# x block 3 requested before block 4; block steps, own-token split, key splits and filter taps assigned to other units

## The chip, the cores and the metric

One Trainium2 chip, all eight cores, no traffic between cores. A core has TensorE (PE: matmuls; its weight loads are PEld), VectorE (DVE), ScalarE (ACT), GpSimd (POOL) and SyncE (SP, which here issues nearly all DMAs). The metric is device time in microseconds of the slowest core: 375.15 us, the median of three runs (374.72 to 375.42).

## The reference

One layer of a decoder in float32, for a prompt of 1024 tokens and eight short samples of 4 tokens:

```
xn = RMSNorm(x);  z = xn @ w_in -> q, k, v (12 heads each), GLU value, GLU gate, gates a, b
A: 3 groups of 4 heads, dilated windows (128,1), (512,4), (2048,16), RMSNorm of q and k per head,
   softmax outputs of the groups merged by their denominators, then 256 -> D
B: GLU -> causal depthwise conv of width 31 -> LayerNorm -> swish -> projection
h = sigmoid(a)*A + sigmoid(b)*B;  x = x + h @ w_out;  x = x + SwiGLU(RMSNorm(x))
```

Updated key/value windows and convolution states are outputs too.

## The kernel before

Each core owns 128 prompt tokens and one sample (4 tokens). Features lie on the 128 partitions; D = 1024 is 8 tiles. The core computes its own 132 tokens for everything, and the keys and values of all tokens before them again, since no core talks to another. Keys and values need accuracy, so weights and x are split there into a high part in fp32r and the rest (low part), and three products are summed; the other units multiply float32.

**Weights** come in chunks of 128x1024 (512 KB), numbered in the order of use, into ten buffers. Chunk n can be issued when the last unit that reads chunk n-10 is done. Chunks 0 to 15 are the GLU's, 16 to 21 q, 22 to 25 keys and values of group 0, 26 to 33 gate b, 34 to 37 and 38 to 41 groups 1 and 2, then gate a and the rest. SyncE issues them in this order from one list (L371 and on); whatever it has to wait for holds everything behind it. The x blocks are put into that list with waits of their own (L344 to L352): block 3 reuses the buffer of block 2 and waits until block 2 is split; block 4 reuses block 1's and waits until block 1 and the previous-token part are split.

**x in blocks.** The own tokens are block 0; blocks 1 to 4 are 224 tokens each, going back in time, each [128, 8, 224] (896 KB). For each one: squares on ScalarE (L711), a fold over the 8 tiles on VectorE (L895, three additions), the mean over partitions on TensorE (L446), reciprocal root on ScalarE (L704, L706), scaling in two halves on VectorE (L909), the high part on ScalarE (L722), the low part on VectorE (L919). Two further splits make contiguous copies: own tokens (ScalarE L728, VectorE L927) and the 128 tokens before them (L734, L931). Keys of group 1, second piece, need blocks up to 3; keys of group 2 need all.

**Units.** TensorE runs a list of units, each filling a PSUM bank out of four: 16 for the GLU (0 to 15), q (16 to 21), keys of group 0 (22, 23), values of group 0 (24 to 26), gate b (27 to 34), keys of group 1 (35 to 38), values (39 to 44), keys of group 2 (45 to 50), values (51 to 59), gate a (60 to 67), and the later matmuls. In names: U_Q = 16, U_K0 = 22, U_V0 = 24, U_GB = 27, U_K1 = 35, U_V1 = 39, U_K2 = 45, U_V2 = 51, U_GA = 60. A query or key unit is followed one unit later by a head mean on TensorE (L456), made from squares by ScalarE (L763), and then by the norm on VectorE (L940, L945), which frees the bank.

**Steps.** ScalarE and VectorE run through steps s. At step s each takes the result of unit s-1, ScalarE then the head root of unit s-2, and after this what the tables of the diff put at step s: on ScalarE in the order square, root, high part, key split (L700); on VectorE half of the taps, the head norm of unit s-2, key split low part (L889), fold, scaling, low part, the rest of the taps. TensorE does the x mean of X_MEAN[u] behind unit u. All are program order within their engine. `SPLIT_AT` says which of the 12 key and value chunks is split at which step, `taps_in(s)` how many of the 248 convolution taps (L953, L955; 128x128 each) run at step s; those left over run at step 59, followed by the sample's convolution and the fold for the LayerNorm mean, which TensorE (L533) waits for behind unit 59.

Of the kernel before, what the change touches and what calls it, by code (L numbers as in the profile page):

```python
# [6 lines left out]
F32 = mybir.dt.float32  # L7
F32R = mybir.dt.float32r
ALU = mybir.AluOpType
# [6 lines left out]
KT = D // P  # L16
SEQ = 1024
OWN = SEQ // CORES
# [50 lines left out]
KV0 = (Q0 + 6, Q0 + 18, Q0 + 22)  # L69
# [49 lines left out]
U_Q, U_K0, U_GB, U_GA, U_CO, U_ATT, U_OUT, U_FG, U_DOWN = (first(k) for k in ("q", "k", "gb", "ga", "co", "att", "out", "fg", "down"))  # L119
U_V0, U_K1 = AT_UNIT["v", (0, 0)], AT_UNIT["k", (1, 0, 0)]  # L120
U_V1, U_K2, U_V2 = AT_UNIT["v", (1, 0)], AT_UNIT["k", (2, 0, 0)], AT_UNIT["v", (2, 1)]


def norm_no(u):
# [1 line left out]

SPLIT_AT = {U_Q + 2: [0], U_Q + 4: [1], U_K0: [2], U_K0 + 1: [3], U_GB + 2: [4], U_GB + 3: [5], U_GB + 7: [6], U_K1 + 2: [7],
            U_V1 + 3: [8], U_K2: [9], U_K2 + 1: [10], U_K2 + 3: [11]}  # L130
X_SQUARE = {6: 1, U_Q + 2: 2, U_V0 + 2: 3, U_GB + 3: 4}
X_FOLD = {7: 1, U_Q + 3: 2, U_GB: 3, U_GB + 7: 4}
X_MEAN = {9: 1, U_Q + 5: 2, U_GB + 2: 3, U_K1: 4}
X_RSQRT = {10: 1, U_K0: 2, U_GB + 3: 3, U_K1 + 1: 4}
X_NORM = {9: (0, 0), 10: (0, 1), 12: (1, 0), 13: (1, 1), U_K0: (2, 0), U_K0 + 1: (2, 1), U_GB + 4: (3, 0), U_GB + 5: (3, 1),
          U_K1 + 1: (4, 0), U_K1 + 2: (4, 1)}
X_HI = {11: 0, 14: 1, U_V0: 2, U_GB + 6: 3, U_K1 + 3: 4}
X_LO = {11: 0, 15: 1, U_V0: 2, U_GB + 6: 3, U_K1 + 3: 4}

TAP_ORDER = [(k, tau) for half in range(2) for tau in range(CW) for k in range(4 * half, 4 * half + 4)]  # L140


def taps_in(s):

    for to, n in ((KT, 0), (12, 3), (U_Q, 1), (U_K0, 1), (U_V0, 3), (U_GB, 5), (U_K1, 1), (U_V1, 7), (U_K2, 8), (U_V2, 10)):
        if s < to:
            return n
    return 8


def build(nc, a):
# [51 lines left out]
    xn = perm("xn", [P, KT, OS])  # L203
# [60 lines left out]
    s_xoh, s_xo, s_xbh, s_xb = (sem(n) for n in ("s_xoh", "s_xo", "s_xbh", "s_xb"))  # L264
# [75 lines left out]
    @block.sync  # L340
    def _(sp):
        def load_x(i):
            if i == 2:

                sp.wait_ge(s_xw, KT)
                sp.wait_ge(s_xsq, 1)
            if i == 3:
                sp.wait_ge(s_xlo, 3)
            if i == 4:
                sp.wait_ge(s_xlo, 2)  # L350
                sp.wait_ge(s_xb, 1)
            sp.dma_start(xst[i][:, :, :], a[f"x{i}"]).then_inc(s_xst[i], 16)  # L352

        def load_chunk(n):
            if n >= NRAW:
                used(sp, n - NRAW)
            w = chunk_cols(n)
            sp.dma_start(raw[n % NRAW][:, 0:w], a["weights"][n, :, 0:w]).then_inc(s_raw[n % NRAW], 16)

        sp.dma_start(vec[:, :, :], a["vecs"]).then_inc(s_vec, 16)  # L360
        sp.dma_start(raw[0][:, 0:512], a["weights"][0, :, 0:512]).then_inc(s_half, 16)
        sp.dma_start(raw[0][:, 512:1024], a["weights"][0, :, 512:1024]).then_inc(s_raw[0], 16)
        sp.dma_start(allmean[:, :], a["allmean"]).then_inc(s_const, 16)
        for n in range(1, 4):
            load_chunk(n)
        sp.dma_start(us[:, :, :], a["state"]).then_inc(s_state, 16)

        def cache_copy(g, q, parts):
            keep = (WIN[g] - DS) * 2 * GW
            r = slice(q * keep // parts, (q + 1) * keep // parts)  # L370
            w = keep // parts // 4  # L371
            sp.dma_start(a[f"kvs{g}"][r].rearrange("(r w) -> r w", w=w), a[f"cache{g}"][2 * GW * DS:][r].rearrange("(r w) -> r w", w=w)).then_inc(s_cache, 16)

        for n in range(4, NCHUNK):
            load_chunk(n)
            if n == 10:
                for t, name in ((headmean, "headmean"), (ident, "ident"), (qkw, "qkw")):
                    sp.dma_start(t[:, :], a[name]).then_inc(s_qkw, 16)
            if n == 8:
                sp.dma_start(xres[:, :, :], a["x0"]).then_inc(s_res, 16)  # L380
            if n == 6:
                load_x(1)
            if n == 12:
                load_x(2)
            if n == GB0 + 3:
                load_x(4)
                sp.dma_start(mask[:, :], a["mask"]).then_inc(s_mask, 16)
            if n == KV0[0] + 11:
                load_x(3)
            if n == KV0[1] + 3:  # L390
                sp.wait_ge(s_ut, 1)
                sp.dma_start(a["utail"], ut[:, :, :, :]).then_inc(s_out, 16)
            if n == GA0 + 1:
                cache_copy(0, 0, 1)
                cache_copy(1, 0, 1)
            if GA0 + 1 < n <= GA0 + 8:
                cache_copy(2, n - GA0 - 2, 7)
            if n == GA0 + NRAW - 1:

                sp.wait_ge(s_unit, U_GA)  # L400
                sp.dma_start(smask[:, :], a["smask"]).then_inc(s_cached, 16)
                sp.dma_start(kcT[:, :, :], a["kcT"]).then_inc(s_cached, 16)
                sp.dma_start(vc[:, :, :], a["vc"]).then_inc(s_cached, 16)
                sp.wait_ge(s_kout, NG)
                sp.dma_start(a["keys"], kout[:, :, :, :]).then_inc(s_out, 16)
                freed(sp, U_GA - 1)
                for g in range(2):
                    sp.dma_start(a["values"][g], vblock(VB0[g] + len(VBLOCKS[g]) - 1)).then_inc(s_out, 16)
                sp.dma_start(a["values"][2].rearrange("(r m) w -> m r w", r=NR), vb2[P - OWN // NR:P, 1:8:2, :]).then_inc(s_out, 16)
                sp.dma_start(a["vnew"], vs[:, :, :]).then_inc(s_out, 16)  # L410
        for j in range(KT):
            freed(sp, U_DOWN + j)
            sp.dma_start(a["y"][:, j, :], xres[:, j, :]).then_inc(s_out, 16)
        sp.wait_ge(s_out, 16 * (1 + 1 + NG + 1 + KT))
        sp.wait_ge(s_cache, 16 * 9)
# [19 lines left out]
    def _(pe):  # L435
# [207 lines left out]


        pe.wait_ge(s_warm, 1)
        for _i in range(22):
            T.matmul(ps[:, 5, 0:P], conv[:, 0, 0:P], conv[:, 1, 0:P], start=True, stop=True)
        for u in range(NU):
            kind, i, chunks = UNITS[u]
# [10 lines left out]
            if u and UNITS[u - 1][0] in ("q", "k"):  # L660
                head_mean(u - 1)
            if u in X_MEAN:
                x_mean(X_MEAN[u])
            if u == U_GA - 1:
# [27 lines left out]
    def _(act):  # L692
# [101 lines left out]
        for s in range(NU + 2):  # L794
# [8 lines left out]
            if s >= 2 and s - 2 in NORMS:  # L803
                head_rsqrt(s - 2)
            if s in X_SQUARE:
                x_square(X_SQUARE[s])
            if s in X_RSQRT:
                if s < U_Q:
# [6 lines left out]
            if s == U_Q + 1:  # L815
                xb_hi()
            for i in SPLIT_AT.get(s, []):
                split_hi(i)
# [64 lines left out]
    def _(dve):  # L883
        V = nc.vector
# [29 lines left out]
        def x_lo(i):  # L914
            m = slice(*XM[i])
            dve.wait_ge(s_xhi, i + 1)
            if i:
                src = xst[i][:, :, :].rearrange("p k (r m) -> p k r m", r=NR)
                V.tensor_tensor(xlo[:, :, :, m], src, xhi[:, :, :, m].bitcast(F32), ALU.subtract).then_inc(s_xlo, 1)  # L919
            if i == 0:  # L920
                m = slice(M_OWN, MS - 1)
                dve.wait_ge(s_pad, 1)
                V.tensor_tensor(xlo[:, :, :, MS - 1], xn[:, :, OWN:OS], xhi[:, :, :, MS - 1].bitcast(F32), ALU.subtract)
                V.tensor_tensor(xlo[:, :, :, m], xn[:, :, 0:OWN].rearrange("p k (r m) -> p k r m", r=NR),
                                xhi[:, :, :, m].bitcast(F32), ALU.subtract).then_inc(s_xlo, 1)
                dve.wait_ge(s_xoh, 1)
                V.tensor_tensor(xol[:, :, :], xn[:, :, 0:OWN], xoh[:, :, :].bitcast(F32), ALU.subtract).then_inc(s_xo, 1)  # L927

        def xb_lo():
            dve.wait_ge(s_xbh, 1)  # L930
            V.tensor_tensor(xbl[:, :, :].rearrange("p k (r m) -> p k r m", r=NR), before(xst[1]),  # L931
                            xbh[:, :, :].rearrange("p k (r m) -> p k r m", r=NR).bitcast(F32), ALU.subtract).then_inc(s_xb, 1)
# [140 lines left out]
        for s in range(NU + 2):  # L1073
            if 1 <= s <= NU:
                take(s - 1)
            n = min(taps_in(s), len(TAP_ORDER) - taps_done)
# [3 lines left out]
            if s >= 2 and s - 2 in NORMS:  # L1080
                head_norm(s - 2)
            for i in SPLIT_AT.get(s, []):
                split_lo(i)
            if s in X_FOLD:
                x_fold(X_FOLD[s])
            if s in X_NORM:
                x_norm(*X_NORM[s])
            if s in X_LO:
                x_lo(X_LO[s])
            if s == U_Q + 2:  # L1090
                xb_lo()
            for _i in range(n - n // 2):
                tap(taps_done)
                taps_done += 1
            if s == U_GB + 1:
                dve.wait_ge(s_qblk0, 1)
                dve.drain()
                for hh in range(2):
                    r = slice(HD * hh, HD * hh + HD)
                    to = qblk[r, :, :, :]  # L1100
# [178 lines left out]
```

## Time and profile before

| | |
|---|---|
| median of the runs | 375.15 us |
| the profiled execution | 373.82 us |
| its span, slowest core (2) | 372.0 us |
| spans of cores 0 to 7 | 371.0, 369.7, 372.0, 370.6, 371.8, 368.4, 370.4, 369.9 us |
| granted TensorE clock, mean | 0.995; core 5 1.000 |
| PE, DVE, ACT busy | 361.0, 193.4, 108.4 us |
| HBM traffic over the span | 245 GB/s |

An engine's busy time excludes its waits. TensorE has work in nearly the whole span, so what counts is where it had none and at which clock it ran. Times below are counted from the start of the span of core 2.

### The profile page before, as it was taken

Reading aid. Unit: us, or ns where it says so; the run is one execution under the profiler, and the core shown is the slowest. Engines: PE = TensorE matmul, PEld = TensorE weight load, DVE = VectorE, ACT = ScalarE, POOL = GpSimd, SP = SyncE. Lnnn points to the kernel's source line nnn. Section 1 sums busy time; section 2 is a strip of 40 time slices with the busy share of each in tenths; the row PEclk is TensorE's granted clock in tenths of the full one; section 3 lists DMA queues with packets and bytes.
Section 4 is the critical chain, followed back from the end, with each engine's and each line's share of the span. In section 5 each row is a group of like instructions: output and inputs, shape, how many; then the busy total and the mean of one; then the engine's idle time right before and its main releaser. Section 6 shows DMA issues by size and latency. Waiting matters only on the chain.

```text
span 372.0 us, 7563 instructions; the slowest of 8 cores (368.4 to 372.0 us)
## 1 busy us (share of the span) xinstructions
PE 361.0 (97%) x3066; PEld 349.0 (94%) x3066; DVE 193.4 (52%) x548; ACT 108.4 (29%) x218; POOL 1.9 (1%) x11
## 2 busy tenths in 40 slices
PE   8999898999699999999999999999999999999997
PEld 7999888989699999999979898999999999999997
DVE  1337949978889999979765420543222222210000
ACT  2425367644434324331169142013010101100000
POOL 0000000000000000000000000000000000000000
PEclk9999999999999999999999999999999999999999
DMA  7999999769943057030089996789899999999950
GB/s 179 337 331 310 343 330 342 272 202 319 311 122 122 0 126 239 3 122 3 0 215 346 308 318 216 223 275 292 279 298 303 286 292 298 280 272 276 295 172 15
DMA packets 24313, 86.22 MB, mean 232 GB/s; under 512 B 2948, under 2 KB 5124, under 8 KB 23880
## 3 DMA queue, kind: packets, MB, share of 16 engines
q1 hardware_dynamic: 23992, 85.09, 73.2%
q10 hardware_dynamic: 288, 0.66, 0.9%
q8 instruction: 24, 0.39, 0.5%
q14 instruction: 9, 0.07, 0.1%
HBM read 84.14 MB, written 7.08 MB: 245 GB/s over the span
## 4 chain that ended last, share of the span: by engine, by line
PE 79%; DVE 8%; DMA 8%; ACT 2%; DVEq 1%; issue 1%; ACTq 1%
PE ps L526 51%; DMA raw<-weights 4%; PE ps L481 4%; PE ps L480 4%; PE ps L479 4%; PE ps L496 3%; PE ps L498 3%; PE ps L497 3%; DMA xg<-xg 2%; DVE wlo L889 2%; DVE xsq L895 2%; PE ps L456 2%; DVE xs L909 1%; DMA xs<-x 1%; PE ps L603 1%; PE ps L554 1%
## 5 line engine op out<-in xcount | busy, mean ns | idle before, releaser
L526 PE MATMUL ps<-nx,raw 128*128 128x132 f32 x704 | 79.5, 276 | 0.0
L526 PEld LDWEIGHTS ps<-nx,raw 128*128 128x128 f32 x704 | 79.4, 190 | 0.0
L955 DVE SCALAR_TENSOR_TENSOR conv<-ubuf,vec,conv 128x128 f32<-128x128 f32 x240 | 71.1, 348 | 4.9
L526 PE MATMUL ps<-xn,raw 128*128 128x132 f32 x352 | 41.9, 277 | 0.2 <-DVE qT L940 0.2
L526 PEld LDWEIGHTS ps<-xn,raw 128*128 128x128 f32 x352 | 40.6, 190 | 1.3 <-issue 0.8
L526 PE MATMUL ps<-ax,raw 128*128 128x132 f32 x352 | 39.8, 276 | 0.0
L526 PEld LDWEIGHTS ps<-ax,raw 128*128 128x128 f32 x352 | 39.7, 190 | 0.0
L526 PE MATMUL ps<-xw,raw 128*128 128x162 f32 x256 | 36.4, 301 | 1.6 <-DMA raw<-weights 1.6
L526 PEld LDWEIGHTS ps<-xw,raw 128*128 128x128 f32 x256 | 35.6, 189 | 2.2 <-issue 1.2
L479 PE MATMUL ps<-whi,xhi 128*128 128x256 f32 (+1 forms) x120 | 34.6, 289 | 0.0
L481 PE MATMUL ps<-whi,xlo 128*128 128x256 f32 (+1 forms) x120 | 33.7, 280 | 0.0
L480 PE MATMUL ps<-wlo,xhi 128*128 128x256 f32 (+1 forms) x120 | 33.7, 280 | 0.0
L496 PE MATMUL ps<-xhi,whi 128*128 128x344 f32 (+3 forms) x96 | 33.0, 344 | 0.0
L498 PE MATMUL ps<-xhi,wlo 128*128 128x344 f32 (+3 forms) x96 | 30.9, 322 | 0.0
L497 PE MATMUL ps<-xlo,whi 128*128 128x344 f32 (+3 forms) x96 | 30.9, 322 | 0.0
L1042 DVE SCALAR_TENSOR_TENSOR xres<-ps,xres 128x132 f32<-128x132 f32 x16 | 4.7, 296 | 44.2 <-PE ps L526 44.2
L776 ACT ACTIVATE sil<-sil 128x132 f32<-128x132 f32 x22 | 6.9, 313 | 67.4 <-DVEq L1051 67.3
L1054 DVE TENSOR_TENSOR zs<-ps,rs 128x132 f32<-128x132 f32 x22 | 6.5, 296 | 32.3 <-PE ps L526 32.3
L480 PEld LDWEIGHTS ps<-wlo,xhi 128*128 128x128 f32 (+1 forms) x120 | 20.1, 168 | 1.1
L479 PEld LDWEIGHTS ps<-whi,xhi 128*128 128x128 f32 (+1 forms) x120 | 20.1, 168 | 1.0
L481 PEld LDWEIGHTS ps<-whi,xlo 128*128 128x128 f32 (+1 forms) x120 | 20.1, 168 | 0.8
L496 PEld LDWEIGHTS ps<-xhi,whi 128*128 128x128 f32 x96 | 18.7, 194 | 0.8 <-DVE qT L940 0.2
(167 smaller groups left out, 436.9 us busy)
## 6 DMA issues: line engine op xcount, KB each, us to landing
raw<-weights SPq DMA_DIRECT2D x127, 512.0 KB, 6.3
kvs<-cache SPq DMA_DIRECT2D x7, 584.0 KB, 5.7
xs<-x SPq DMA_DIRECT2D x4, 896.0 KB, 12.4
raw<-weights SPq DMA_DIRECT2D x8, 384.0 KB, 5.2
kcT<-kcT SPq DMA_DIRECT2D x1, 1152.0 KB, 12.4
vc<-vc SPq DMA_DIRECT2D x1, 1152.0 KB, 15.5
kvs<-cache SPq DMA_DIRECT2D x1, 1016.0 KB, 10.6
xg<-xg ACTq DMA_DIRECT2D x2, 324.0 KB, 6.6
```

The costliest lines, as they stand in the source:

```text
L456: T.matmul(ps[:, 4 + q % 2, 0:w], headmean[:, :], sq[q % 2][:, 0:w], start=True, stop=True).then_inc(s_ksum, 1)
L479: T.matmul(out, th[:, k], hi, start=k == 0, stop=False)
L480: T.matmul(out, th[:, k], lo, start=False, stop=False)
L481: mm = T.matmul(out, tl[:, k], hi, start=False, stop=k == KT - 1)
L496: T.matmul(out, hi, xhi[:, k, :, m], start=k == 0, stop=False)
L497: T.matmul(out, hi, xlo[:, k, :, m], start=False, stop=False)
L498: mm = T.matmul(out, lo, xhi[:, k, :, m], start=False, stop=k == KT - 1)
L526: mm = T.matmul(bank(u), raw[n % NRAW][:, o:o + P], x[:, k, :], start=k == 0, stop=k == nk - 1)
L776: A.activation(sil[i % 2][:, :], sil[i % 2][:, :], ACT.Silu).then_inc(s_sil, 1)
L889: V.tensor_tensor(wlo[n % NRAW][:, :], raw[n % NRAW][:, :], whi[i % NW][:, :].bitcast(F32), ALU.subtract).then_inc(s_lo, 1)
L895: last = V.tensor_tensor(xsq[:, 0:n, :, m], xsq[:, 0:n, :, m], xsq[:, n:2 * n, :, m], ALU.add)
L955: V.scalar_tensor_tensor(dst, src, w, dst, ALU.mult, ALU.add)
```

## The change

It rewrites the tables: at which step each operation of a block stands, where two of the key splits, two of the gate-phase splits, the own-token low part and the previous-token low part stand, and how many taps run in which step. In SyncE's list block 3 is put behind chunk 29, and block 4 with the mask behind chunk 36. Two warm-up matmuls are added.

```diff
-SPLIT_AT = {U_Q + 2: [0], U_Q + 4: [1], U_K0: [2], U_K0 + 1: [3], U_GB + 2: [4], U_GB + 3: [5], U_GB + 7: [6], U_K1 + 2: [7],
+SPLIT_AT = {U_Q + 3: [0], U_Q + 5: [1], U_K0: [2], U_K0 + 1: [3], U_GB + 3: [4], U_GB + 4: [5], U_GB + 7: [6], U_K1 + 2: [7],
             U_V1 + 3: [8], U_K2: [9], U_K2 + 1: [10], U_K2 + 3: [11]}
-X_SQUARE = {6: 1, U_Q + 2: 2, U_V0 + 2: 3, U_GB + 3: 4}
-X_FOLD = {7: 1, U_Q + 3: 2, U_GB: 3, U_GB + 7: 4}
-X_MEAN = {9: 1, U_Q + 5: 2, U_GB + 2: 3, U_K1: 4}
-X_RSQRT = {10: 1, U_K0: 2, U_GB + 3: 3, U_K1 + 1: 4}
-X_NORM = {9: (0, 0), 10: (0, 1), 12: (1, 0), 13: (1, 1), U_K0: (2, 0), U_K0 + 1: (2, 1), U_GB + 4: (3, 0), U_GB + 5: (3, 1),
-          U_K1 + 1: (4, 0), U_K1 + 2: (4, 1)}
-X_HI = {11: 0, 14: 1, U_V0: 2, U_GB + 6: 3, U_K1 + 3: 4}
-X_LO = {11: 0, 15: 1, U_V0: 2, U_GB + 6: 3, U_K1 + 3: 4}
+X_SQUARE = {6: 1, 13: 2, U_V0 + 2: 3, U_K1: 4}
+X_FOLD = {7: 1, U_Q + 1: 2, U_GB: 3, U_K1 + 1: 4}
+X_MEAN = {9: 1, U_Q + 3: 2, U_GB + 2: 3, U_K1 + 2: 4}
+X_RSQRT = {10: 1, U_Q + 4: 2, U_GB + 3: 3, U_K1 + 3: 4}
+X_NORM = {9: (0, 0), 10: (0, 1), 13: (1, 0), 14: (1, 1), U_Q + 4: (2, 0), U_Q + 5: (2, 1), U_GB + 4: (3, 0), U_GB + 5: (3, 1),
+          U_V1: (4, 0), U_V1 + 1: (4, 1)}
+X_HI = {11: 0, 15: 1, U_K0 + 1: 2, U_GB + 6: 3, U_V1 + 2: 4}
+X_LO = {12: 0, U_Q: 1, U_K0 + 1: 2, U_GB + 6: 3, U_V1 + 2: 4}
...
-    for to, n in ((KT, 0), (12, 3), (U_Q, 1), (U_K0, 1), (U_V0, 3), (U_GB, 5), (U_K1, 1), (U_V1, 7), (U_K2, 8), (U_V2, 10)):
+    for to, n in ((KT, 0), (12, 2), (U_Q, 1), (U_K0, 1), (U_V0, 2), (U_GB, 5), (U_K1, 1), (U_V1, 7), (U_K2, 7), (U_V2, 10)):
         if s < to:
             return n
-    return 8
+    return 9
...
             if n == GB0 + 3:
+                load_x(3)
+            if n == KV0[1] + 2:
                 load_x(4)
                 sp.dma_start(mask[:, :], a["mask"]).then_inc(s_mask, 16)
-            if n == KV0[0] + 11:
-                load_x(3)
...
-        for _i in range(22):
+        for _i in range(24):
             T.matmul(ps[:, 5, 0:P], conv[:, 0, 0:P], conv[:, 1, 0:P], start=True, stop=True)
...
-                dve.wait_ge(s_xoh, 1)
-                V.tensor_tensor(xol[:, :, :], xn[:, :, 0:OWN], xoh[:, :, :].bitcast(F32), ALU.subtract).then_inc(s_xo, 1)
+
+        def xo_lo():
+            dve.wait_ge(s_xoh, 1)
+            V.tensor_tensor(xol[:, :, :], xn[:, :, 0:OWN], xoh[:, :, :].bitcast(F32), ALU.subtract).then_inc(s_xo, 1)
...
             if s == U_Q + 2:
+                xo_lo()
+            if s == U_K0:
                 xb_lo()
```

## Rows read from the trace of the kernel before

**Rows 1.** The page: busy time, share of the span, instructions.

```profile
PE 361.0 (97%) x3066; PEld 349.0 (94%) x3066; DVE 193.4 (52%) x548; ACT 108.4 (29%) x218; POOL 1.9 (1%) x11
```

**Rows 2.** Waits of TensorE: line, releaser, us in total, times, longest.

```profile
PE ps L446 <- DVE xsq L895: 3.6, 2, 3.0
PE ps L456 <- ACT sq L763: 1.5, 1, 1.5
...
PE ps L526 <- DVE qT L940: 0.2, 1, 0.2
```

**Rows 3.** Timeline of TensorE: start, length, instructions, idle before in brackets.

```profile
56.56 0.49 PE L456 MATMUL ps<-sq,headmean 128*128 128x132 f32 x2 [1.50 <-ACT sq L763]
...
83.86 0.65 PE L446 MATMUL ps<-xsq,allmean 128*128 128x224 f32 x2 [0.59 <-DVE xsq L895]
...
100.13 0.65 PE L446 MATMUL ps<-xsq,allmean 128*128 128x224 f32 x2 [2.98 <-DVE xsq L895]
```

**Rows 4.** Stretches: PE, PEld, DVE, ACT, POOL busy, granted clock, DMA share, GB/s.

```profile
55.00:60.00 5.00, 3.27 (x27) 3.02 (x27) 3.64 (x5) 4.33 (x11) 0.00 (x0) 1.00 1.03 350
...
100.00:105.00 5.00, 4.87 (x21) 4.88 (x22) 4.78 (x17) 0.84 (x2) 0.00 (x0) 0.66 0.29 68
```

**Rows 5.** The chain that ended last: start, length, piece.

```profile
105.99 0.54 PE ps L456 x2
110.16 0.55 PE ps L456 x2
...
114.45 0.54 PE ps L456 x2
...
184.77 0.23 PE ps L533 x2
```

**Rows 6.** Timeline of ScalarE at the first key split.

```profile
55.29 1.04 ACT L700 CAST whi<-raw 128x1024 fp32r<-128x1024 f32 x1 [1.67 <-DMA raw<-weights]
```

**Rows 7.** Timeline of VectorE.

```profile
56.36 1.23 DVE L889 TENSOR_TENSOR wlo<-raw,whi 128x1024 fp32r<-128x1024 f32 x1 [3.95 <-ACT whi L700]
...
68.38 1.22 DVE L889 TENSOR_TENSOR wlo<-raw,whi 128x1024 fp32r<-128x1024 f32 x1
69.51 1.53 DVE L909 SCALAR_TENSOR_TENSOR xs<-xs,vec,rsx 128x224 f32<-128x224 f32 x4
70.96 1.30 DVE L955 SCALAR_TENSOR_TENSOR conv<-ubuf,vec,conv 128x128 f32<-128x128 f32 x4
...
72.81 2.03 DVE L919 TENSOR_TENSOR xlo<-xs,xhi 128x1792 fp32r<-128x1792 f32 x1
...
81.55 2.26 DVE L895 TENSOR_TENSOR xsq<-xsq 128x896 f32<-128x896 f32 x3 [2.41 <-ACT xsq L711]
```

**Rows 8.** Timeline of SyncE's DMA issues.

```profile
58.80 0.33 SPq L352 DMA_DIRECT2D xs<-x  x1
...
59.66 9.26 SPq L358 DMA_DIRECT2D raw<-weights  x4
74.86 0.33 SPq L352 DMA_DIRECT2D xs<-x  x1
77.91 3.93 SPq L358 DMA_DIRECT2D raw<-weights  x4
```

**Rows 9.** DMAs issued in 59.0:59.9 (two), 74:75: count, KB, us to landing.

```profile
xs<-x SPq DMA_DIRECT2D x1, 896.0 KB, 9.4
raw<-weights SPq DMA_DIRECT2D x1, 512.0 KB, 12.1
...
xs<-x SPq DMA_DIRECT2D x1, 896.0 KB, 4.9
```

**Rows 10.** Timeline of VectorE at the end of the taps.

```profile
163.23 0.57 DVE L945 SCALAR_TENSOR_TENSOR kT<-ps,qkw,rs 128x344 f32<-128x344 f32 x1 [0.41 <-ACT rs L706]
163.72 14.91 DVE L955 SCALAR_TENSOR_TENSOR conv<-ubuf,vec,conv 128x128 f32<-128x128 f32 x49
...
182.12 0.80 DVE L971 TENSOR_TENSOR lsq<-lsq 128x264 f32<-128x264 f32 x2
```

## The prediction

> **What bounds the kernel now.** I read five things, in this order: busy time of each engine, what TensorE waited for, TensorE's own timeline around those waits, the two engines that had caused them, and the sync queue with its landings. TensorE is busy 361.0 of 372.0 us [rows 1], so a gain can only be idle time or slow clock on TensorE, some 11 us in all. The waits that name another engine's work are few: 3.6 us for VectorE's fold of squares, 1.5 us for ScalarE's square of a query tile, 0.2 us for VectorE's query norm [rows 2]. The timeline puts them at three places [rows 3]. At 55.06 to 56.56 the head mean of q2 waits; at 83.27 to 83.86 the mean of block 3 waits; at 97.15 to 100.13 the mean of block 4 waits. The last one also costs clock: the granted clock is 0.66 of full in 100 to 105, that is partly its lower level (1.2 of 2.4 GHz), after it was at full speed in 55 to 60 in spite of the idle 1.50 us there [rows 4]. Its price is in the chain: between the small matmuls that bracket them, the key unit after the wait (36, 328 columns) takes 105.99 - 100.78 = 5.21 us, and the later unit 38 of the same width 114.45 - 110.71 = 3.74 us [rows 3, 5]. Difference 1.47 us.
>
> Why each wait: ScalarE stood before the first key split until chunk 22 had landed at 55.29 (1.67 us of idleness put down to the DMA [rows 6]), with the square of q2 queued behind it in program order. VectorE had no squares of block 3 until 81.55, having idled 2.41 us [rows 7], because x block 3 was asked for only at 74.86 [rows 8], when block 2 had been split (72.81 and 2.05 [rows 7]). And fold 4 was done only as TensorE went on at 100.13 [rows 3]: it is at step 34, in line behind block 3's last subtraction and a key split, while TensorE needs it right behind unit 35.
>
> **The change part by part.** The profiled execution took 373.82 us for a slowest span of 372.0; the median of the runs shown is 375.15. I form a difference in the profiled execution and take it off both.
>
> *1. Key split 0 from step 18 to 19, split 1 from 20 to 21.* At step 19 ScalarE first squares q2 and then waits for the chunk, so q2's head mean is not held. q3's square now stands behind the split: it is free at 55.29 + 1.04 + 0.3 = 56.6, and TensorE, through with q3 at 55.06, does one head mean (0.3), the moved x mean (0.5) and q4 first. A unit of this kind takes 1.8 us: from 84.4 to 97.15 there are five gate units and key unit 35 of 3.7 [rows 3, 5]. So it gets there at 57.6. Gain: 1.50 us [rows 3], and the 0.23 us for the query norm behind it, together 1.73. Key unit 22 comes behind q5, so past 59.5; its split is done at 56.36 + 1.2 = 57.6 [rows 7].
>
> *2. Block 2 earlier.* Square at step 13 instead of 18, fold 17 for 19, mean 19 for 21, reciprocal root 20 for 22, scaling 20 and 21 for 22 and 23, both splits 23 for 24. Each instruction stays as long as it was; the order alone changes. The earlier square needs block 2 in place at about 40.5; an estimate of its landing: it is issued ten chunks ahead of chunk 22, which landed at 55.29 [rows 6], and at 350 GB/s [rows 4] a chunk is 1.5 to 1.6 us, so at 39 to 40. VectorE's line from its first key split (start 56.36, set by the chunk, not by the steps) to block 2's last subtraction now holds: 4 key splits of 1.13 (68.38 to 69.51), 2 half scalings of 1.45 (69.51 to 70.96), the previous-token subtraction (128x1024, so also 1.13), 6 taps of 0.30, 4 query norms of 0.3 [rows 7, 10]: 4.5 + 2.9 + 1.1 + 1.8 + 1.2 = 11.5, that is 67.9. Key split 3 is the last of these; in the kernel before it ended at 69.51, and the value unit that needs it comes 1.73 earlier now, as it does, so no new wait. Block 2's subtraction adds 2.05: 70.0 instead of 74.86.
>
> *3. x block 3 asked for behind chunk 29.* The sync queue is at this point before 58.80 (block 4's place now [rows 8]) and stands there until 70.0. Everything behind it stands too: chunks 30 to 33, today issued from 59.66 [rows 8]. The first is needed by unit 31, at 81.5 + 0.5 + 1.8 = 83.8. The queue is empty by then, so block 3 lands as it does today, 4.9 us later [rows 9]: 74.9. Chunks at 350 GB/s [rows 4] are 1.5 to 1.6 us each: 76.5 to 81.3 for 30 to 33, no wait. Chunk 34 is issued when unit 26 is done, 77.91 - 1.73 = 76.2 [rows 8], and lands behind them at 82.9, chunk 35 at 84.5, 36 at 86.
>
> Then block 3: square 76.6, fold 78.8 (2.2), so its mean, due on TensorE at 83.27 - 1.73 = 81.5, no longer waits: gain 0.59 [rows 3]. From here the weights set the pace, since ScalarE's key splits 4 and 5 keep their steps: split 4 waits for chunk 34, 83.9, VectorE 85.0; split 5 85.5 and 86.7; scalings 88.1 and 89.9 with a tap between; ScalarE's copy 1.7, 91.6; subtraction 93.6. Key unit 36 needs it when unit 35 is through, 97.15 - 2.32 = 94.8. It holds with 1.2 to spare.
>
> *4. Block 4 later.* Asked for behind chunk 36 (about 78), together with the mask; both land by 90 in the backlog. Square at 35 (about 93), fold at 36, mean behind unit 37, scaling at 39 and 40, splits at 41. Fold: 93.6, then 0.3 + 0.3 for the taps of steps 33 and 34, 1.2 key split 6, 7 and 3 taps (3.0), fold 2.2: 100.6; the mean is due when unit 37 is through, 94.8 + 3.74 + 0.6 + 3.7 = 102.8. So the wait of 2.98 goes [rows 3], and with it the 1.47 of clock. The group 2 keys need block 4 split at unit 45, with unit 38 and six value units still between; its subtraction is some 18 us behind the fold on VectorE's line.
>
> Sum for the front: 1.73 + 0.59 + 2.98 + 1.47 = 6.77 us.
>
> *5. Taps moved to the end.* The 248 taps are now spread 8, 4, 6, 4, 15, 8, 28, 42, 60, and the rest at 9 a step. Behind the last key norm (step 52) there are 60 instead of 49. The row has 14.91 us for 49, 0.304 each [rows 10]: +3.34 us. This tail hangs on the last key norm, which waits on ScalarE today (idle 0.41 [rows 10]), so it begins 6.77 us earlier, as TensorE does. Today the tail ends at 182.92 and TensorE reaches the LayerNorm mean at 184.77 [rows 5, 10]: 1.85 us of cover. 3.34 - 1.85 = 1.49 us of a new wait of TensorE. VectorE must also be at that norm in time: from 93.6 it has 145 taps (44.1), 6 key splits (6.8), fold, 2 scalings and block 4's subtraction (7.1), 9 key norms of 0.5 (4.5), together 62.5, that is 156.1, against 163.23 - 6.77 = 156.5. It is just in time; what it is late by adds to the wait.
>
> *6. The rest.* The own-token low part leaves step 11 for 18, where VectorE idled before (3.95 us ahead of the key split [rows 7]); its consumer is unit 25, past 69. Two more warm-up matmuls are bounded by nothing and by 0.6 us (four passes of 0.16, the start of unit 0 being set by its weights); I take nothing, being nearest to that wait.
>
> Result: 6.77 - 1.49 = 5.3 us. 373.82 becomes 368.5, and the median 375.15 becomes **369.9 us**.
>
> Weighed against a page: the trace has block 4 issued at 58.80 with mask and chunk right behind it, and they land in order, 9.4 us after its issue against 12.1 after 59.66 [rows 8, 9]. The Trainium skill, page "DMA: Bandwidth & Descriptors", section "Queues, rings and completion order", says that completion on one issuing engine's rings is not first in, first out. By it block 3 need not land ahead of the chunks issued behind it; what that would cost is rival B. The trace so far speaks for order.
>
> **The rivals.**
> A. *The line of block 3 is late.* The spare 1.2 us before unit 36 and 0.4 us before the last key norm rest on landings. With chunks at 2 us instead of 1.6, chunk 35 comes 2.4 us later and unit 36 waits about 1.2; what VectorE loses goes into the tail as well. For it: the queue stands idle some 5 us up to 70.0. Against it: 350 GB/s in a full stretch [rows 4]. 2 to 3 us of the gain gone: 372.3.
> B. *Block 3 shares the rings with chunks 30 to 33.* It then lands when all 3.0 MB are in: 8.6 us at 350 GB/s, and the 2.3 us by which a lone block (4.9 us) exceeds its own 0.92 MB at that rate, so at 80.9. Square 82.6, fold 84.8; the mean due at 81.5 waits 3.3 us, longer than the wait that lowered the clock [rows 3, 4]. Net 5.3 - 3.3 = 2.0, with the clock 0.5: 373.2 to 374.6.
> C. *The tail isn't a wait.* If VectorE runs its taps in free places that I counted as full, the whole front stays: 375.15 - 6.8 = 368.4. Against it: tap order is fixed and the tail has no idle time in it [rows 10].
> D. *Slower.* The tail's 1.49 us is paid whatever the front gives, at the LayerNorm mean. It decides as soon as less than 1.5 us of the front arrives; if VectorE, full from 56 to 178 us, hands every gain back, the time is 375.15 + 1.5 = 376.6. For it: VectorE's margins of 0.4 and 1.2 us. Against it: it idled 3.95, 2.41 and more before 97 [rows 7].
> E. *The request doesn't come earlier* (block 2 is split no sooner than today): then its subtraction comes up to 4.9 us later, 98.5, and unit 36 waits up to 3.7 of the 5.3: 370 to 373.5, about 372.
>
> **How the numbers follow.** Forecast 0.57 (369.2 to 371.0 its own range), A 0.17, B 0.07, C 0.08, D 0.06, E 0.05. 368.3 to 373.2 leaves out D, most of B and a strip below C, a little under 2 in 10 with half of A's upper part. A measurement of this kernel tells 0.2% (0.75 us) from no change. Slower than that is D, 0.05; within it is what remains of D and B's upper end, 0.04; faster 0.91.
>
> **What would show it.** Right: no wait of q2's head mean; block 3 asked for near 70 and landed by 75; no idle TensorE near 97 and the granted clock full in 95 to 105; a new wait of about 1.5 us of the LayerNorm mean (L533) for VectorE's fold near 178; VectorE's tail of taps as one piece of 60. Wrong: a wait of L446 or of a key unit for VectorE's low part above 1 us, block 3 landing with the chunks, a key norm that is late because of VectorE, or a tail wait above 3 us. A wait of unit 31 for weights would refute part 3.

## The result, and the profile of the changed kernel

| | before | changed |
|---|---|---|
| median of 21 runs | 374.98 us | 373.30 us |
| ratio | | 0.9959, 95% interval 0.9945 to 0.9973 |
| the profiled execution | 373.82 us | 374.86 us |
| spans of its cores 0 to 7 | 368.4 to 372.0 us | 365.8, 371.2, 370.1, 370.0, 366.7, 373.0, 368.3, 371.6 us |

By the ratio the change is worth 1.5 us (0.41%), where 5.3 were forecast. The profiled execution lies 1.6 us above the median. What it shows first is the spread: three cores (0, 4, 6) finish at 365.8 to 368.3, close to the 366.7 that the prediction's sum gives for a span, and five do not. The time is that of the slowest core.

In many executions, whatever the kernel, some cores had a lowered clock over the whole span, so ratios leave such executions out, and beside them I give the mean span of the undisturbed cores (mean granted clock 0.97 or more) over all runs of a kernel, against the same for the kernel before on the same chip. By this measure the changed kernel is at 368.9 here and in a second set of runs (changed_again), the kernel before at 370.9 to 372.4.

Waits of TensorE on core 5, the slowest (columns as in [rows 2]):

```profile
PE ps L496 <- ACT gates L757: 3.0, 1, 3.0
PE ps L533 <- DVE lsq L973: 1.6, 1, 1.6
...
PE ps L479 <- DVE wlo L889: 0.4, 1, 0.4
```

The waits of [rows 2] are gone on this core; on core 1, 1.0 us of the one at L456 is left. The second line is the forecast wait at the LayerNorm mean. The first is new, and was not forecast at this size. It is at key unit 36, on TensorE's timeline of core 5:

```profile
98.12 0.61 PE L496 MATMUL ps<-xhi,whi 128*128 128x328 f32 x1 [3.04 <-ACT gates L757]
```

The stretches of core 5, which answer to [rows 4]:

```profile
95.00:100.00 5.00, 1.96 (x8) 1.91 (x8) 3.92 (x5) 4.16 (x6) 0.00 (x0) 0.73 1.01 363
100.00:105.00 5.00, 5.00 (x22) 4.90 (x20) 4.70 (x14) 0.28 (x1) 0.00 (x0) 0.59 1.11 283
```

And its chain, which answers to [rows 5]:

```profile
104.68 0.54 PE ps L456 x2
...
109.41 0.38 PE ps L446 x2
...
113.51 0.54 PE ps L456 x2
```

Unit 36 took 104.68 - 98.12 = 6.56 us, unit 38 of the same width 113.51 - 109.79 = 3.72, which is 2.84 less. Against unit 36 itself on cores 0, 4 and 6, where it ran at full clock (3.82 us on TensorE's timeline, 6.40 on core 5), it is 2.58. So this one wait cost 3.04 us of idle time and 2.6 to 2.8 us of lowered clock. The same place cost 2.98 and 1.47 in the kernel before: on this core nothing of it was gained. The waits on cores 1, 2, 3 and 7 are 2.1 to 2.7 us, with 1.2 to 1.5 us of clock behind each.

**Who held unit 36.** The profile names ScalarE's copy of a gate tile. VectorE's timeline of core 5 says otherwise:

```profile
88.11 1.23 DVE L889 TENSOR_TENSOR wlo<-raw,whi 128x1024 fp32r<-128x1024 f32 x1 [4.78 <-ACT whi L700]
...
95.99 2.03 DVE L919 TENSOR_TENSOR xlo<-xs,xhi 128x1792 fp32r<-128x1792 f32 x1 [1.50 <-ACT xhi L722]
```

Block 3's low part ends at 98.02, and TensorE goes on at 98.12. It was forecast for 93.6. The gate copy that the profile names ended at 97.25. The line above tells why it is late: VectorE idled 4.78 us in front of key split 4, behind which the scaling of block 3 stands. ScalarE, same core:

```profile
77.69 1.71 ACT L711 ACTIVATE xsq<-xs 128x1792 f32<-128x1792 f32 x1 [3.41 <-DMA xs<-x]
...
87.04 1.04 ACT L700 CAST whi<-raw 128x1024 fp32r<-128x1024 f32 x1 [3.64 <-DMA raw<-weights]
```

SyncE's issues on core 5 (block 3, chunks 30 to 36, block 4), then how long block 3 and chunk 34 (issued at 76.70) took to land:

```profile
70.84 0.33 SPq L352 DMA_DIRECT2D xs<-x  x1
71.21 7.62 SPq L358 DMA_DIRECT2D raw<-weights  x7
78.93 0.57 SPq L352 DMA_DIRECT2D xs<-x  x1
```

```profile
xs<-x SPq DMA_DIRECT2D x1, 896.0 KB, 6.8
...
raw<-weights SPq DMA_DIRECT2D x1, 512.0 KB, 10.3
```

Block 3 landed after 6.8 us (4.9 in [rows 9]), at 77.6. The chunks that had stood behind its wait came after it, five of them in the 9.4 us up to 87.0: 1.87 us each, not 1.5 to 1.6. Chunk 34 was the last of the five. Core 0 of the same execution, where block 3 took 4.4 us, had no wait at unit 36. ScalarE there:

```profile
73.39 1.71 ACT L711 ACTIVATE xsq<-xs 128x1792 f32<-128x1792 f32 x1 [1.01 <-DMA xs<-x]
...
81.48 1.04 ACT L700 CAST whi<-raw 128x1024 fp32r<-128x1024 f32 x1
```

Its key split 4 is 5.6 us earlier than on core 5 and waits for no weights. On the three cores that finish early block 3 took 4.4 to 4.5 us, on the five others 6.4 to 7.0.

Theory (queue): by standing behind chunk 29, block 3's wait holds chunks 30 to 33 although they could go out sooner (by 65.2 to 67.6 in x3_behind_33_again below); they are moved in one burst after block 3, push chunk 34 back, and by the order of steps hold block 3's own scaling. Rivals: the memory is slow at that moment whatever the list says; or unit 36 really waits for ScalarE's gate copy.

### The profile page after: what moved, and what is told of

Its sections match the earlier page's. It is cut to its first block, busy times and chain, and to the rows that moved or that the text cites. A ratio compares the mean times of both kernels' runs of the same rounds, so it can differ in the third digit from the quotient of the medians.

```text
span 373.0 us, 7571 instructions; the slowest of 8 cores (365.8 to 373.0 us)
## 1 busy us (share of the span) xinstructions
PE 362.1 (97%) x3070; PEld 350.4 (94%) x3070; DVE 193.2 (52%) x548; ACT 107.8 (29%) x218; POOL 3.6 (1%) x11
## 4 chain that ended last, share of the span: by engine, by line
PE 75%; DVE 10%; DMA 9%; DVEq 2%; issue 2%; ACT 1%; ACTq 1%
PE ps L526 51%; DMA raw<-weights 7%; DVE conv L957 4%; PE ps L496 3%; PE ps L498 3%; PE ps L497 3%; PE ps L479 2%; PE ps L481 2%; PE ps L480 2%; DMA xg<-xg 2%; PE ps L456 2%; DVEq L952 2%; DVE xs L909 1%; DVE wlo L889 1%; PE ps L603 1%
## 5 line engine op out<-in xcount | busy, mean ns | idle before, releaser
L496 PE MATMUL ps<-xhi,whi 128*128 128x344 f32 (+3 forms) x96 | 33.3, 347 | 3.0 <-ACT gates L757 3.0
L776 ACT ACTIVATE sil<-sil 128x132 f32<-128x132 f32 x22 | 6.9, 313 | 67.4 <-DVEq L1053 67.3
L496 PEld LDWEIGHTS ps<-xhi,whi 128*128 128x128 f32 x96 | 19.2, 200 | 3.8 <-ACT gates L757 3.3
```

The costliest lines, as they stand in the source:

```text
L496: T.matmul(out, hi, xhi[:, k, :, m], start=k == 0, stop=False)
L776: A.activation(sil[i % 2][:, :], sil[i % 2][:, :], ACT.Silu).then_inc(s_sil, 1)
```

## Experiments

**1. Block 3 behind chunk 33.** One line of the changed kernel:

```diff
-            if n == GB0 + 3:
+            if n == KV0[0] + 11:
                 load_x(3)
```

> The changed kernel with one line of the sync queue's list moved: block 3 is asked for behind chunk 33 (its old place) instead of behind chunk 29, so chunks 30 to 33 no longer stand behind its wait; the request itself still goes out when block 2 is split, near 70 us. Theory (queue): in the changed kernel chunks 30 to 35 come in one burst behind block 3, chunk 34 lands 10 us after its issue and holds key split 4, and by the order of steps the scaling of block 3 behind it. Here block 3 should land 4.5 to 5.5 us after its issue, chunk 34 within 6 us of its issue (near 82), key split 4 should wait for weights under 1 us, no core should idle before unit 36, no core's clock should be lowered there, and the time should be 369 to 370.5 us. Rival (memory): the rate at that moment is low because all cores ask at once, whatever stands in the list; then chunk 34 still takes 8 us or more and unit 36 still waits 2 to 3 us: 372.5 to 374. Rival (gates): unit 36 waits for ScalarE's copy of a gate tile, as the profile names it; then only a change of ScalarE's order helps and the wait stays 2 to 3 us.

Measured: the spans of two undisturbed cores 364.7 and 365.0 us in the profile, no wait at L496 on any core; the mean of undisturbed cores 365.5 against 370.9, and one execution of 368.74 us with all eight cores undisturbed. Only the two undisturbed cores count for the wait, since the other cores of changed_again have none either. A second run gives a time.

> The changed kernel with block 3 asked for behind chunk 33, once more, for a time against the kernel before on a chip where the cores are undisturbed. Theory (queue): no wait before unit 36 on any core, the LayerNorm mean waits 1.4 to 1.6 us, 368.5 to 369.5 us, ratio 0.983 to 0.986 to the kernel before. Rival (memory): 372 us or more with waits of 2 us before unit 36 on several cores.

Measured: 369.81 us, ratio 0.9824 (0.9797 to 0.9851); the mean of undisturbed cores 366.6 against 372.4. No core waits at L496. All eight cores lie within 365.6 to 367.4, all at clock 1.000. The slowest, core 3: first its issues (block 3; chunks 34 to 36), then the landings of block 3 and chunk 34, then ScalarE.

```profile
71.16 0.33 SPq L352 DMA_DIRECT2D xs<-x  x1
77.00 2.13 SPq L358 DMA_DIRECT2D raw<-weights  x3
```

```profile
xs<-x SPq DMA_DIRECT2D x1, 896.0 KB, 5.3
raw<-weights SPq DMA_DIRECT2D x1, 512.0 KB, 6.1
```

```profile
76.51 1.70 ACT L711 ACTIVATE xsq<-xs 128x1792 f32<-128x1792 f32 x1 [1.91 <-DMA xs<-x]
...
83.59 1.03 ACT L700 CAST whi<-raw 128x1024 fp32r<-128x1024 f32 x1
```

Block 3 is asked for no earlier than in the changed kernel. Chunk 34 lands at 83.1 instead of 87.0, and key split 4 waits for no weights. The queue theory holds. The memory rival is right in one thing: block 3 still took 5.2 to 6.9 us over the eight cores, where it had taken 4.4 to 4.9 on all eight in the kernel before. But that alone held nobody. Why it takes longer is open. The gates rival falls: ScalarE's order is unchanged and the wait is gone.

**2. Key splits 4, 5 and 6 later**, the list as changed. This frees block 3's scaling from the late chunks instead of making the chunks early.

```diff
-U_GB + 3: [4], U_GB + 4: [5], U_GB + 7: [6],
+U_GB + 6: [4], U_GB + 7: [5], U_K1: [6],
```

> The changed kernel with key splits 4, 5 and 6 at steps 33, 34 and 35 instead of 30, 31 and 34, so that the scaling of block 3 no longer stands behind chunks 34 and 35 in ScalarE's and VectorE's order; the sync queue's list as in the changed kernel. Theory (queue, through the order of steps): chunk 34 still lands 9 to 10 us after its issue, but block 3's low part ends 3 us or more earlier (near 92 on the slow cores), unit 36 waits under 1 us and the time is 369.5 to 371. Rival (memory alone): block 3's own late landing (6.5 to 7 us) is what holds it; then the low part comes at most 1 us earlier and the time stays within 1 us of the changed kernel. Rival (gates): wait unchanged.

Measured: in the profiled execution all cores at 365.6 to 367.2, 368.99 us, clock 1.000; the mean of undisturbed cores 366.6 against 370.9. Unit 36 (328 columns) waits on no core. In its place unit 35 (320 columns), which reads the first of the key chunks split later, waits 0.6 us on each of the eight, and the clock stays at 1.00. TensorE on core 5:

```profile
91.09 0.39 PE L496 MATMUL ps<-xhi,whi 128*128 128x320 f32 x1 [0.64 <-ACT gates L757]
```

Core 5, VectorE: the scaling now runs ahead of the key split.

```profile
84.15 1.53 DVE L909 SCALAR_TENSOR_TENSOR xs<-xs,vec,rsx 128x224 f32<-128x224 f32 x4
...
90.86 2.02 DVE L919 TENSOR_TENSOR xlo<-xs,xhi 128x1792 fp32r<-128x1792 f32 x1
```

So both links of the chain are shown: lateness of the chunks (experiment 1) and the step order through which it reaches block 3 (this one). Taking away either suffices. Here block 3 landed in 4.4 to 4.5 us on four cores and in 6.6 to 6.8 on the others, and its low part ended 23.0 to 23.1 us after its request on all eight, which again tells that its own landing did not decide.

**3. The whole list as before**, all else as changed: block 4 and mask behind chunk 29, block 3 behind chunk 33.

> The changed kernel with the whole list of the sync queue as before: block 4 and mask behind chunk 29, block 3 behind chunk 33. All steps and taps as changed. This takes away the order of requests for which the change is named, and keeps the rest. Theory (queue): block 4 now goes out when the previous-token part is split, near 67 us, with mask and chunks 30 to 33 behind it, and block 3 near 70.5 behind 3.4 MB; it lands near 80 to 82, its mean waits 2 to 4 us and unit 36 may wait as well: 372 to 376 us, slower than x3_behind_33. Rival (the order of the two blocks makes no difference, since what matters is when block 2 is split): as x3_behind_33, 368.5 to 369.5.

Measured: 381.41 us, ratio 1.0124 (1.0103 to 1.0146), slower than the kernel before and 11.6 us over x3_behind_33_again. Waits of TensorE and ScalarE's square of block 3 on core 0:

```profile
PE ps L446 <- DVE xsq L895: 8.7, 1, 8.7
```

```profile
87.24 1.70 ACT L711 ACTIVATE xsq<-xs 128x1792 f32<-128x1792 f32 x1 [12.45 <-DMA xs<-x]
```

The mean of block 3 waits 3.7 to 8.7 us over the eight cores. The direction was expected, the size was not (2 to 4 us of wait, 372 to 376 us). On core 0 block 3 was asked for at 71.6 and came at 87.2, behind block 4, mask and four chunks, asked for from 67.4. So the order of the two blocks matters a lot once the steps are moved. Of the three lists tried with these steps the best has block 3 ahead of block 4 and behind the chunks that are free to go.

**4. The new list in the kernel before**, steps and taps as before.

> The kernel before with only the list of the sync queue changed (block 3 behind chunk 29, block 4 and mask behind chunk 36), steps and taps as before. Theory: block 3 goes out near 74.9 as before, now ahead of chunks 30 to 33, which stand behind its wait; block 4 goes out near 80 and lands near 92, while ScalarE's square of block 4 stands at step 30, so ScalarE holds all gate copies until then and TensorE runs out of banks: 8 to 12 us slower, 383 to 387. Rival (a late block 4 is hidden, the order of requests alone is worth its gain): within 1 us of the kernel before or faster.

Measured: two executions at 387.0 and 389.5 us, ratio 1.0357 (1.0285 to 1.0428); mean of undisturbed cores 382.9 against 371.2. Core 4, waits of TensorE:

```profile
PE ps L526 <- ACT gates L757: 7.3, 2, 6.6
PE ps L446 <- DVE xsq L895: 6.1, 2, 4.4
```

ScalarE on the same core, key split 4 and the square of block 4:

```profile
90.57 1.04 ACT L700 CAST whi<-raw 128x1024 fp32r<-128x1024 f32 x1 [6.91 <-DMA raw<-weights]
...
96.82 1.70 ACT L711 ACTIVATE xsq<-xs 128x1792 f32<-128x1792 f32 x1 [5.03 <-DMA xs<-x]
```

As expected: with ScalarE's square of block 4 at step 30, a late block 4 stops the gate copies and TensorE runs out of banks. The list and the steps of block 4 belong together. The late chunk behind block 3's burst shows here too, in the 6.91 us before key split 4.

**5. Taps as before.** The table of taps put back, once with block 3 behind chunk 33, once in the changed kernel, each in two sets.

```diff
-(12, 2), ... (U_V0, 2), ... (U_K2, 7), (U_V2, 10)):  ...  return 9
+(12, 3), ... (U_V0, 3), ... (U_K2, 8), (U_V2, 10)):  ...  return 8
```

> As x3_behind_33, and the taps spread as in the kernel before (11 more of them ahead of the last key norm, 49 behind it). Theory: the wait of the LayerNorm mean for VectorE's fold (1.6 to 2.0 us in the changed kernel) goes or falls under 0.4 us, if the 11 taps find room in VectorE's idle time before; time 1.3 to 1.8 us under x3_behind_33, so 367.5 to 369. Rival: VectorE is full between block 3 and the last key norm, the 11 taps make that norm late by as much and the wait stays: same time as x3_behind_33.

> Block 3 asked for behind chunk 33 and the taps spread as in the kernel before, once more, for a time. Theory: 1.0 to 1.6 us under x3_behind_33_again (367.2 to 368.3), no wait of the LayerNorm mean for VectorE. Rival (VectorE full before the last key norm): same time as x3_behind_33_again.

> The changed kernel with the taps spread as in the kernel before, all else as changed. Prices the moved taps alone. Theory: 1.3 to 1.8 us faster than the changed kernel (near 371.7), with the wait of unit 36 as it was (2 to 3 us on most cores), since taps do not stand between block 3's steps there. Rival (VectorE full): no difference within 0.5 us.

> The changed kernel with the taps spread as before (list of the sync queue as changed), once more for a time. Prices the moved taps. Theory: 1.0 to 1.6 us under changed_again, unit 36 waiting as there. Rival: VectorE full, no difference.

Measured, with block 3 behind chunk 33: 368.6 us, ratio 0.979 (0.9768 to 0.9812), 1.2 us under the new spread in the same set; mean of undisturbed cores 1.7 and 1.5 us lower in the two sets. With the list as changed: mean 366.8 in both sets against 368.9, and two executions at 370.42 and 371.33 us beside one of the changed kernel at 374.55 and 373.8 to 375.64 for the kernel before. The wait of L533 is gone in all of them, while unit 36 still waits where the list is as changed: 2.2 and 2.3 us on two of the four undisturbed cores of the first profile, 1.2 to 2.9 on seven of the eight cores of the second. VectorE's tail, changed kernel (core 5), which answers to [rows 10]:

```profile
162.29 0.58 DVE L947 SCALAR_TENSOR_TENSOR kT<-ps,qkw,rs 128x344 f32<-128x344 f32 x1
162.96 18.15 DVE L957 SCALAR_TENSOR_TENSOR conv<-ubuf,vec,conv 128x128 f32<-128x128 f32 x60
```

and with taps as before (x3_behind_33_old_taps_again, core 7):

```profile
159.81 14.93 DVE L957 SCALAR_TENSOR_TENSOR conv<-ubuf,vec,conv 128x128 f32<-128x128 f32 x49
...
180.09 1.25 DVE L1120 TENSOR_TENSOR conv<-conv,ps 128x1056 f32<-128x1056 f32 x1 [1.06 <-PE ps L533]
```

In the last line it is VectorE that waits for TensorE's mean (L533), no longer the other way round. The 11 taps take 3.2 us, hidden in idle time of VectorE if they stand earlier. Moved, they cost 1.2 to 2.1 us: the change would have been better without them.

**6. Another spread**, 3 taps in each gate unit and none in steps 16 to 23.

```diff
+(12, 3), (U_Q, 1), (U_V0, 0), (U_GB, 5), (U_K1, 3), (U_V1, 7), (U_K2, 8), (U_V2, 10)):  ...  return 8
```

> Block 3 asked for behind chunk 33, with another spread of taps: 3 in steps 8 to 11, 1 in 12 to 15, none in 16 to 23, 5 in 24 to 26, 3 in 27 to 34 (where VectorE idles 3 us and more for weights), 7, 8, 10 and 8 after that, so 45 behind the last key norm. Theory: block 2 is split 2 us sooner (near 67), so block 3 comes sooner, the value unit's wait of 0.4 to 0.6 us for key split 3 goes, and no LayerNorm wait: 366.5 to 367.8, at or under the variant with the old spread. Rival (VectorE full in the gate units): block 3's low part comes 2 us later than with the old spread, and unit 36 waits: 368 or more.

Measured: 367.94 us, ratio 0.9777 (0.9756 to 0.9799); mean of undisturbed cores 365.3 against 365.1 for the old spread. No LayerNorm wait. But block 3 went out at 69.3 to 70.1 on seven cores and at 72.2 on one (69.3 to 72.7 with the old spread), hardly sooner and not by 2 us, and unit 36 waits 0.8 to 1.2 us on four cores and 0.2 to 0.75 on the others, a part of what the rival expected. The time can't be told from that of the old spread. These two are the fastest here, 2.1 to 2.2% under the kernel before.

**7. Key splits 0 and 1 alone**, in the kernel before.

```diff
-SPLIT_AT = {U_Q + 2: [0], U_Q + 4: [1]
+SPLIT_AT = {U_Q + 3: [0], U_Q + 5: [1]
```

> The kernel before with only key splits 0 and 1 moved by one step (18 to 19, 20 to 21). It prices part 1 of the prediction by itself. Prediction's step: the wait of q2's head mean (1.5 us, up to 2.9 on other cores) goes, everything to the value units comes 1.7 us earlier. Theory: VectorE is full from the first key split to block 3's low part, so TensorE only gets to the mean of block 4 earlier and waits 1 to 2 us longer there (4 to 5 us instead of 2.98), and the time is within 0.8 us of the kernel before. Rival (prediction's additive sum): 1.7 us faster.

Measured: the mean of undisturbed cores is 370.4 against 371.2, a gain of about 0.8 us; a ratio can't be given. TensorE on core 0:

```profile
57.69 0.65 PE L446 MATMUL ps<-xsq,allmean 128*128 128x224 f32 x2 [0.17 <-DVE xsq L895]
...
81.58 1.01 PE L446 MATMUL ps<-xsq,allmean 128*128 128x224 f32 x2 [2.09 <-DVE xsq L895]
...
98.22 0.65 PE L446 MATMUL ps<-xsq,allmean 128*128 128x224 f32 x2 [1.69 <-DVE xsq L895]
```

The wait of q2's head mean is gone. My expectation here was wrong in place: not the mean of block 4 waits longer (1.69; 2.97 on this core before), but that of block 3 does (2.09; 0.17 on this core before). Done alone, the part saves time that is mostly handed back where block 3 is late.

## Why the prediction was wrong

- **Part 1** (key splits 0 and 1): the wait it removes went, on core 5 and most others; core 1 still has 1.0 us. By itself it gives about 0.8 us (experiment 7) of the 1.73 forecast. That the earlier block 3 brings out the rest was not run by itself.
- **Part 2** (block 2 earlier): right. Block 2 was split at 70.8 on core 5 and at 68.9 on core 0; forecast 70.0.
- **Part 3** (block 3 behind chunk 29): this step failed. The issue times were right (70.84 and 76.70 for 70.0 and 76.2). The landings were not: block 3 took 6.8 us, taken as 4.9 from a transfer with an empty queue behind it [rows 9], and the chunks behind it 1.87 us each, taken as 1.5 to 1.6 from the rate of one core in one stretch [rows 4]. The two errors, 1.9 and 1.4 us, and a request 0.8 us late add to 4.1 us at chunk 34 (87.0 for 82.9). Key split 4 waits for that chunk, and block 3's scaling stands behind the split, so the low part came 4.4 us late (98.0 for 93.6), while 1.2 us were spare. The prediction saw that chunks 30 to 33 stand behind the wait, asked only when they are needed themselves (they never were late), and not what their burst does to the chunk after them.
- **Size of the miss at unit 36**: 3.04 us, and behind it the clock, 2.6 to 2.8. Together they are 5.6 to 5.9 of the 6.4 us by which the profiled execution (374.86) lies above its forecast (368.5). The prediction counted the clock in rival B, not in rival A, and by 1.47 us, the reading of one core: in the kernel before, the same wait cost nothing of the clock on cores 5 and 6. Rival A named this mechanism and gave it 0.17 and 372.3; with 1.47 us of clock it would have been 373.8, and the median is 373.3. The prediction also named the sign, a key unit that waits over 1 us for VectorE's low part.
- **Part 4** (block 4 later): right. Its mean waits on none of the eight cores (109.41 on core 5). But on five of them TensorE lost most of the 2.98 and 1.47 us again at the same place, in front of unit 36.
- **Part 5** (taps): right in mechanism and size. 1.49 us forecast, 1.6 to 2.0 measured over the cores, 60 taps in 18.15 us.
- **The sum**: 5.3 us. With chunks 30 to 33 set free it comes: 5.4 and 5.8 us on undisturbed cores in two sets, and 6.6 us on the slowest core by the ratio 0.9824. This agrees as a total; the terms of the sum were not run one by one.
- **Rivals**: C fell (the tail is a wait). B fell: block 3 landed 9.4 us ahead of chunk 34, the fifth behind it, and not with the chunks. D and E fell as such, but old_list shows that a slower outcome was near, by the order of requests.

On the chances: A stood at 0.17 because 1.2 us seemed spare. It was the remainder of a sum with two landings in it, one read from a transfer with nothing behind it.

## What to carry over

A transfer that has to wait for a buffer is better placed behind the transfers of its queue that could go at once; here what it held up came as a burst and delayed the next one, though none of the held ones was late. Where a step order makes one chain stand behind another's weights, price the landing on a loaded queue and on the slowest core, and add the clock to the wait. Before spreading filler work over an engine's idle time, look which wait closes the stretch: the 11 taps moved behind the last key norm made the tail 3.2 us longer and TensorE wait 1.6 to 2.0 us, and ahead of it they made it wait for nothing.

## What the runs showed of the hardware

- With the chunks right behind it, block 3's landing falls in two groups. In the changed kernel it took, on cores 0 to 7, 4.4, 6.9, 6.4, 6.6, 4.4, 6.8, 4.5 and 7.0 us; in splits45_late 4.4, 6.7, 6.7, 4.5, 6.8, 4.5, 6.6 and 4.4; in after_old_taps_again 4.8, 6.9, 7.0, 4.4, 7.1, 4.4, 4.7 and 6.4. Of the pairs 0/1, 2/3, 4/5 and 6/7 one is quick and the other slow in 11 of 12, and which one changes from execution to execution: in all 11 it is the one that asked first, each core's time counted from its own start. That looks like two cores sharing a path, one served first. The Trainium skill, page "DMA: Bandwidth & Descriptors", section "Bandwidth", says that two cores of one memory domain each get about half of its bandwidth when both stream. The traces agree that a pair's loads slow each other, but not in equal halves; no run here takes one core of a pair away, so the cause is argued and not shown. The split isn't there in every kernel: it was 4.4 to 4.9 us on all cores of the kernel before, and 5.2 to 6.9 in x3_behind_33_again.
- The idle time alone doesn't tell what the clock will cost. In the kernel before, the mean of block 4 waited 3.0 us on all eight cores. From its start to the next head mean it was 4.22 us on cores 5 and 6, and 5.56 to 5.69 on the six others, 1.3 to 1.5 more. In the changed kernel 3.04 us before unit 36 cost 2.6 to 2.8. In after_old_taps_again 2.9 us at the same place lowered the clock on core 4 and not on core 5. Waits of 0.6 us at unit 35 (splits45_late) left it at full speed. Core 5 of the kernel before, the stretch that answers to the last line of [rows 4]:

```profile
100.00:105.00 5.00, 5.00 (x34) 4.84 (x33) 4.85 (x17) 2.38 (x4) 0.00 (x0) 1.00 0.30 58
```

- The profile put TensorE's wait down to a gate copy that had ended 0.87 us before unit 36 began. The instruction that ended 0.10 us before the start, VectorE's low part of block 3, was the right one, as experiments 1 and 2 show.
